# A Hyena branch on one Trainium2 core: where norm, bias and gate are applied, and when the gate is loaded

**Profile.** One profiled execution on the slowest core, in us unless ns is written; L12 is line 12 of the kernel. 1 busy time (PEld: TensorE's weight loads), 2 busy tenths in 40 slices (PEclk: granted clock), 3 DMA queues, 4 the chain that ended last, 5 costly groups with the idle time before them and its releaser, 6 DMA issues. The chain is left out here.

```text
span 4243.7 us, 74670 instructions
## 1 busy us (share of the span) xinstructions
PE 4081.9 (96%) x29523; PEld 2547.0 (60%) x29523; DVE 2779.3 (65%) x4228; ACT 1212.5 (29%) x2579; POOL 1893.9 (45%) x1498
## 2 busy tenths in 40 slices
PE   6999999999999999999997999999999998999998
PEld 3455544444444444444446888876666665888887
DVE  5677755542457768896725666657676776678776
ACT  4112211111211211111114555555555653010000
POOL 1322233333233343333329989944454554344442
PEclk8999999999999999999998999999999999999999
DMA  8233222223243442425247789847776877746542
GB/s 288 69 97 103 83 81 90 80 100 105 86 159 93 112 122 78 130 80 157 95 141 200 215 241 269 217 119 221 223 228 213 244 227 250 247 159 208 189 147 102
DMA packets 519332, 665.16 MB, mean 157 GB/s; under 512 B 122048, under 2 KB 412808, under 8 KB 508364
## 3 DMA queue, kind: packets, MB, share of 16 engines
q1 hardware_dynamic: 472090, 530.36, 40.9%
q0 software_dynamic: 26448, 104.86, 7.8%
q10 hardware_dynamic: 20450, 25.17, 1.7%
HBM read 442.75 MB, written 217.53 MB: 156 GB/s over the span
## 5 line engine op out<-in xcount | busy, mean ns | idle before, releaser
L1534 PE MATMUL proj_b<-shared_S,proj_tw 128*128 128x512 f32 x1920 | 848.1, 593 | 0.0
L1534 PEld LDWEIGHTS proj_b<-shared_S,proj_tw 128*128 128x128 f32 x1920 | 360.4, 190 | 432.6 <-issue 431.9
L1534 PE MATMUL proj_b<-shared_A,shared_wt 128*128 128x512 f32 x1280 | 576.9, 593 | 7.2 <-PEq L159 6.6
L863 POOL TENSOR_TENSOR proj_tw<-shared_wt 128x512 f32<-128x512 f32 x80 | 114.7, 1434 | 882.6 <-PE proj_b L1534 822.6
L1534 PEld LDWEIGHTS proj_b<-shared_A,shared_wt 128*128 128x128 f32 x1280 | 243.6, 190 | 311.5 <-issue 311.1
L1534 PE MATMUL proj_b<-shared_A,proj_tw 128*128 128x512 f32 x640 | 287.9, 592 | 3.1 <-DVE proj_u L1176 3.1
L1534 PE MATMUL proj_b<-shared_S,shared_wt 128*128 128x512 f32 x640 | 290.1, 596 | 0.0
L1079 ACT ACTIVATE proj_v<-proj_b 128x512 f32<-128x512 f32 x80 | 47.8, 597 | 662.4 <-PE proj_b L1534 662.4
L1171 DVE TENSOR_TENSOR proj_u<-proj_b,proj_u 128x512 f32<-128x512 f32 x80 | 55.2, 691 | 274.9 <-PE proj_b L1534 274.7
L1898 DVE SCALAR_TENSOR_TENSOR delta_la<-delta_kkq,bridge_region,delta_wm 128x256 f32<-128x256 f32 (+1 forms) x288 | 121.6, 464 | 172.9 <-PE delta_kkq L1998 172.9
L1534 PEld LDWEIGHTS proj_b<-shared_A,proj_tw 128*128 128x128 f32 x640 | 121.4, 190 | 156.9 <-issue 149.5
(11 more groups left out here) (409 smaller groups left out, 9116.9 us busy)
## 6 DMA issues: line engine op xcount, KB each, us to landing
shared_wt<-in_w_in_dram POOLq DMA_DIRECT2D x80, 1024.0 KB, 6.1
scratch_bounce_f<-tail_first SPq DMA_DIRECT2D x128, 256.0 KB, 4.3
bridge_region<-scratch_bounce_f SPq DMA_DIRECT2D x32, 1024.0 KB, 7.8
scratch_bounce_i<-fft_yi SPq DMA_DIRECT2D x64, 512.0 KB, 3.4
fft_second<-scratch_bounce_i SPq DMA_DIRECT2D x32, 1024.0 KB, 8.3
scratch_hy<-shared_hA SPq DMA_DIRECT2D x48, 512.0 KB, 2.6
delta_ring<-scratch_NV SPq DMA_DIRECT2D x96, 256.0 KB, 4.1
delta_ring<-scratch_KQ SPq DMA_DIRECT2D x88, 256.0 KB, 4.3
```

Source lines behind the costliest of these rows:

```text
L863: pool.tensor_tensor(T3, w[:, hi, second], w[:, lo, second], ALU.subtract).then_inc(combined, 1)
L1534: last = pe.matmul(bank[:, :], weights[:, k, :], aa[operand][:, k, :], start=(k == 0), stop=(k == KH - 1))
```

**Old kernel.**

| what | value |
|---|---|
| time before, median of 3 runs | 4249.71 us (4247.92 to 4253.87) |
| the profiled execution | 4245.79 us, span 4243.7 us |
| PE busy | 4081.9 us (96%) |
| DVE busy | 2779.3 us (65%) |
| ACT busy | 1212.5 us (29%) |
| POOL busy | 1893.9 us (45%) |
| clock granted to TensorE, mean | 0.986 of full |

**Computes.**

```python
full = full * lax.rsqrt(jnp.sum(full * full, axis=0, keepdims=True) + EPS)
hf = jnp.fft.rfft(full, axis=0)

def long_conv(u, hf, bias):
    seqlen = u.shape[1]
    uf = jnp.fft.rfft(u, n=2 * seqlen, axis=1)
    y = jnp.fft.irfft(uf * hf[None], n=2 * seqlen, axis=1)[:, :seqlen]
    return y + u * bias

def hyena(p, lp, rows, row_len):
    ...
    z = x1 * long_conv(v, hf[:, 0], bias[0])
    z = x2 * long_conv(z, hf[:, 1], bias[1])
    return z * jax.nn.silu(p['z_b'].astype(f32))
```

**Change tried.** VectorE makes the output in three operations instead of two, the first two in place in PSUM: times the norm, plus the data, times the gate, into the data's buffer. GpSimd makes one pass, data times bias, in place of three. The gate's four loads move from the head of a step to behind the fourth filter read, in the loop over h, and wait only for the outputs of the step before. The waits on `gated` and `z_done` become waits on `weighted`, on the emptied banks and on `shaped`.

```diff
@@ -2150,7 +2150,7 @@
         f_in, f_written = [kit.sem("f_in0"), kit.sem("f_in1")], kit.sem("f_written")
         i_written, o_in = [kit.sem("i_written0"), kit.sem("i_written1")], [kit.sem(f"o_in{c}") for c in range(4)]
         decayed, cleared, squared, added = (kit.sem(x) for x in ("decayed", "cleared", "squared", "added"))
-        rooted, normed, gated, z_done, y_stored = (kit.sem(x) for x in ("rooted", "normed", "gated", "z_done", "y_stored"))
+        rooted, normed, weighted, shaped, y_stored = (kit.sem(x) for x in ("rooted", "normed", "weighted", "shaped", "y_stored"))
 
         def wait(eng, sem, value):
 
@@ -2201,6 +2201,15 @@
                             for back in range(2):
                                 dst = T["bounce_f"][t % 2, back:P:2, 4 * c:4 * c + 4, r, :]
                                 sp.dma_start(dst, ya[64 * r:64 * r + 64, 4 * c:4 * c + 4, back, :]).then_inc(f_written, 16)
+
+                def gate_loads(t):
+                    cb, o = t // 2, t % 2
+                    if t:
+                        read(sp, "O", t - 1, N2 // 2 - 1)
+                    for b in range(2):
+                        src = T["hy"][KT + 2 * cb + b] if o == 0 else T["zb"][2 * cb + b]
+                        for e in range(2):
+                            sp.dma_start(ga[64 * e:64 * e + 64, b, :, :], src[e:N1:2, :, :]).then_inc(ga_in, 16)
 
                 def filter_read(t, c):
                     if c >= 2:
@@ -2224,12 +2233,7 @@
                         read(sp, "Z", cb - 1, 7)
                         sp.dma_start(T["yT"][2 * cb - 2:2 * cb, :, :].rearrange("h p t -> p h t"), yt).then_inc(y_stored, 16)
                         sp.wait_ge(y_stored, 16 * cb)
-                    wait(sp, z_done, PAIR * t)
-                    for b in range(2):
-                        src = T["hy"][KT + 2 * cb + b] if o == 0 else T["zb"][2 * cb + b]
-                        for e in range(2):
-                            sp.dma_start(ga[64 * e:64 * e + 64, b, :, :], src[e:N1:2, :, :]).then_inc(ga_in, 16)
-                    wait(sp, gated, 3 * t)
+                    wait(sp, weighted, t)
                     sp.dma_start(bias[:, :], T["hy_bias"][0][o:o + 1, cb * CB:(cb + 1) * CB].broadcast_to([P, CB])).then_inc(bias_in, 16)
                     if t == STEPS - 1:
                         epsq, _, _, dng = tail_norm(L)
@@ -2243,6 +2247,8 @@
                         sp.dma_start(by_four(T["bounce_i"][t % 2], h, 4), yi[:, 4 * (h % 2):4 * (h % 2) + 4, :]).then_inc(i_written[h % 2], 16)
                         if h in (0, 2):
                             filter_read(t, h // 2 + 2)
+                        if h == 2:
+                            gate_loads(t)
                     for i in range(2):
                         sp.wait_ge(i_written[i], 64 * (t + 1))
                     for c in range(4):
@@ -2365,7 +2371,8 @@
                         empty_data(t, 3)
                         empty_turn(t, 0)
                         ready(act, "S", t, 0)
-                        wait(act, gated, 3 * t)
+                        if t:
+                            read(act, "O", t - 1, N2 // 2 - 1)
                         act.activation(norm[:, :], bank("S", t, 0)[:, 0:CB], ACT.Sqrt, bias=eps[:, 0:1]).then_inc(emptied["act"], 1)
                         for h in range(PAIR):
                             empty_data_spectrum(t, h)
@@ -2392,17 +2399,13 @@
                             pool.wait_ge(added, t * 2 * PAIR + n)
                             pool.tensor_tensor(acc[:, :], acc[:, :], sq[:, n % 2, :], ALU.add).then_inc(added, 1)
 
-                def gating(t):
+                def weighting(t):
                     data = u[:, block_of(t), :, :, :]
-                    over = lambda row: row[:, :].rearrange("p (b c) -> p b c", b=2).unsqueeze(2).broadcast_to([P, 2, N2, P])
+                    over = bias[:, :].rearrange("p (b c) -> p b c", b=2).unsqueeze(2).broadcast_to([P, 2, N2, P])
                     ready(pool, "D", t, N2 - 1)
-                    pool.wait_ge(ga_in, 64 * (t + 1))
-                    pool.tensor_tensor(data, data, ga[:, :, :, :], ALU.mult).then_inc(gated, 1)
                     pool.wait_ge(bias_in, 16 * (t + 1))
-                    pool.wait_ge(gated, 3 * t + 1)
-                    pool.tensor_tensor(data, data, over(bias), ALU.mult).then_inc(gated, 1)
-                    pool.wait_ge(normed, t + 1)
-                    pool.tensor_tensor(ga[:, :, :, :], ga[:, :, :, :], over(norm), ALU.mult).then_inc(gated, 1)
+                    pool.tensor_tensor(data, data, over, ALU.mult).then_inc(weighted, 1)
+
                 def merge_weights():
                     last = STEPS - 1
                     ready(pool, "D", last, N2 - 1)
@@ -2429,7 +2432,7 @@
                 for t in range(STEPS):
                     if t == STEPS - 1:
                         merge_weights()
-                    gating(t)
+                    weighting(t)
                     if t + 1 < STEPS:
                         sums(t + 1)
                 merge_operands()
@@ -2479,15 +2482,22 @@
                         dve.tensor_copy(yc[:, :, :, n, :].rearrange("p b k r -> p b r k"), bank("D", t, n)[:, :].rearrange("p (b r k) -> p b r k", b=2, r=2)).then_inc(emptied["dve"], 1)
 
                 def outputs(t, c):
+                    over = norm[:, :].rearrange("p (b c) -> p b c", b=2).unsqueeze(2).broadcast_to([P, 2, 2, P])
                     for n in (2 * c, 2 * c + 1):
                         if n == 0:
-                            dve.wait_ge(gated, 3 * t + 3)
+                            dve.wait_ge(weighted, t + 1)
+                            dve.wait_ge(normed, t + 1)
+                            dve.wait_ge(ga_in, 64 * (t + 1))
                         ready(dve, "O", t, n)
-                        gate = ga[:, :, 2 * n:2 * n + 2, :].rearrange("p b m c -> p b (m c)")
-                        data = u[:, block_of(t), :, 2 * n:2 * n + 2, :].rearrange("p b m c -> p b (m c)")
-                        dve.tensor_tensor(gate, halves(bank("O", t, n)), gate, ALU.mult).then_inc(emptied["dve"], 1)
-                        read(dve, "O", t, n)
-                        dve.tensor_tensor(data, gate, data, ALU.add).then_inc(z_done, 1)
+                        place = (slice(None), slice(None), slice(2 * n, 2 * n + 2), slice(None))
+                        out = bank("O", t, n)[:, :].rearrange("p (b m c) -> p b m c", b=2, m=2)
+                        data = u[:, block_of(t), :, 2 * n:2 * n + 2, :]
+                        done = 2 * (PAIR * t + n)
+                        dve.tensor_tensor(out, out, over, ALU.mult).then_inc(shaped, 1)
+                        dve.wait_ge(shaped, done + 1)
+                        dve.tensor_tensor(out, out, data, ALU.add).then_inc(shaped, 1)
+                        dve.wait_ge(shaped, done + 2)
+                        dve.tensor_tensor(data, out, ga[place], ALU.mult).then_inc(emptied["dve"], 1)
 
                 def empty_out(cb):
                     for n in range(1, 8, 2):
@@ -2633,7 +2643,7 @@
                     if c == 0:
                         pe.wait_ge(u_in, 64 * (t // 2 + 1))
                     if t % 2:
-                        pe.wait_ge(z_done, PAIR * (t - 1) + 2 * c + 2)
+                        read(pe, "O", t - 1, 2 * c + 1)
                     for n in range(4 * c, 4 * c + 4):
                         b = take("D", t, n)
                         for h in range(2):
@@ -2718,7 +2728,7 @@
                             last.then_inc(filled, 1)
 
                 def results(cb):
-                    pe.wait_ge(z_done, 2 * PAIR * (cb + 1))
+                    read(pe, "O", 2 * cb + 1, N2 // 2 - 1)
                     for n in range(8):
                         b = take("Z", cb, n)
                         for m in range(4):
```

**Predicted.** TensorE was taken to set the time while the Hyena steps run. Delayed write, credit, late rounds and end summed as 8 x (4.5 - 3 + 0.2) + 2, given as about +14 us, to 4264 us; 8 in 10 between 4238 and 4284.

**After the run.** The edit cost 1.2% of the run time.

| what | before | after |
|---|---|---|
| time, median of 4 runs each | 4250.66 us (4247.92 to 4253.87) | 4302.8 us (4300.06 to 4306.61) |
| ratio | | 1.0123, 95% interval 1.0111 to 1.0134 |
| profiled execution | 4245.79 us, span 4243.7 | 4302.49 us, span 4300.5 |
| POOL busy | 1893.9 us | 1749.7 us |
| DVE busy | 2779.3 us | 2817.9 us |

The change makes the kernel 52 us slower, 1.2%. The prediction had the direction, and 4264 us with a range up to 4284.

The account below looks back on a forecast made before the run.

Parts of the forecast that it names:

- GpSimd's relief buys nothing: GpSimd loses two of three passes of 8.9 us, but nobody waited for it, so no time is gained.
- VectorE's third operation fits: In a TensorE round of about 6.9 us, VectorE's work grows from about 5.0 to 6.4 us and still fits.
- late rounds: VectorE rounds that finish late in a Hyena step: about 0.5 us a step in words, 0.2 in the sum.
- 2 us at the end: Last step, no data products between outputs: VectorE, 2.2 us per bank against TensorE's 1.7, falls behind, costing 2 us.
- The delayed write: The h = 3 bounce write queues behind the gate's 2.1 MB; ScalarE waits for its buffer, 4 to 5 us a step lost.
- the landing time: The write of h = 3, issued at 3082.89, would land near 3095; ScalarE wants its buffer again at 3090.45.
- The credit for the old place: Moving the gate's load from the step's head may remove TensorE's 3.47 us issue gap: 1 to 3 us a step back.
- The other side: Writes pass the loads or loads find a free queue, issue gaps vanish: 8 x 2 us faster, 4234 us; over 0.2% faster: 0.18.

**Why the prediction was right in direction and wrong in size.**

**The main cause.** The 52 us are the gate's loads in their new place. With these four loads alone put back at the head of the step, and all else left changed, the kernel takes 4249.05 us against 4248.8 us of the kernel before (ratio 1.000, interval 0.999 to 1.001). In the new place 2.1 MB of gate stand between a filter read of 1.05 MB and the write of the inverse of h = 3, the fourth of eight in a step. That write lands 13.2 to 15.3 us after it is issued, where it had taken 4.0 to 5.7 us. In step t = 2 it is 14.7 us, and ScalarE, which needs its buffer again after 6.7 us, waits 8.0 us there. In all eight steps it waits 68.0 us, where it had waited 4.5 us in all. TensorE works from what ScalarE copies and stands with it: its wait for these copies grew from 10.4 to 43.4 us. Behind the wait its granted clock is lower (0.50 in the 2.9 us after it in step t = 2, where it had been 1.00), and its busy time for the same matmuls grew by 19.0 us.

**GpSimd's relief buys nothing: right, as far as the runs go.** It does 144 us less (1893.9 to 1749.7 us busy), and the kernel with this relief and VectorE's added work, but the loads in their old place, takes what it took before. The two weren't run apart.

**VectorE's third operation fits: right, and the time it was charged with did not show.** The forecast put 0.2 us a step into its sum for late rounds (0.5 in its text) and 2 us at the end, where the outputs run without data products between them; it counted 16 PSUM banks there, and there are 8. Operations in place in PSUM took 0.70 us, and VectorE still had 0.5 us idle in a round. The stretches that hold the rounds were in no step more than 0.01 us longer than before. At the end, from the last reads of the inverse to the last store of the branch, 39.4 us passed against 39.3 before. There TensorE stands twice in the kernel after, 2.78 us for VectorE's last output and then 5.20 us:

```profile
3653.41 1.73 PEld L2735 LDWEIGHTS fft_b<-tail_ident,tail_u 128*128 128x128 f32 x16 [2.78 <-DVE tail_u L2500]
3660.34 3.28 PEld L2735 LDWEIGHTS fft_b<-tail_ident,tail_u 128*128 128x128 f32 x16 [5.20 <-DVE tail_first L2546]
```

Before, it did not stand at the first of these places, and longer at the second, so VectorE's lag fell into a wait that was there already:

```profile
3607.77 3.09 PEld L2725 LDWEIGHTS fft_b<-tail_ident,tail_u 128*128 128x128 f32 x16 [8.93 <-DVE tail_first L2536]
```

**The delayed write: right in mechanism, wrong in size. This is the step that failed.** The prediction had the write land 12 us after its issue and ScalarE waiting from 7.6 us on, and so put 4.5 us a step into its sum. In step t = 2 it was 14.7 and 6.7 us, and the wait 8.5 us a step in the mean. The step that failed is the landing time: it counted the gate's 2.1 MB and left out the filter read's 1.05 MB, issued 0.5 us ahead of them and landed only 9.2 us after its issue, 5.4 us after the write was issued. From the write's issue to its landing the DMA engines were 0.99 busy and moved 3.7 MB at 252 GB/s: what was left of the filter read and of the gate, the write itself, and a part of the write behind it. The price of a wait was off too. Of 8.5 us, 1.6 us had been idle before, while the lower clock and the issue gaps came on top. All in all the stretch from this write on grew by 67.0 us, 8.4 us a step where 4.5 were forecast. The lower clock had no term in the prediction.

**The credit for the old place: too large.** TensorE's issue gap of 3.47 us, which ended in the moment the gate had landed, was taken as the old price of the loads and 3 us a step were credited. The stretch ahead of the new place did shrink, but by 12.4 us in eight steps, 1.6 us a step; a gap of 3 us or more had stood there only in two of them (3.47 and 3.01 us). And gaps of 2.9 to 4.7 us turned up behind the loads' new place in six of the eight steps. What makes these gaps isn't shown by the profile; that they go with a burst of loads is seen in both kernels.

**The sum redone.** The forecast's own terms, 8 x (4.5 - 3 + 0.2) + 2, give 15.6 us and not 14. With the two stretches as measured, 67.0 lost and 12.4 won back, and nothing for VectorE and GpSimd, it is 54.6 us; measured 52.1 us.

**The other side.** The forecast's strongest way to a faster kernel was that the writes pass the loads. They did not. With the loads on GpSimd's queue, so that the write no longer stood behind them in its own, it still landed 13.5 to 15.2 us after its issue, and the kernel took 4298.13 us. In three steps TensorE also waited up to 8.4 us for the filter read. With half of the loads moved it took 4261.5 us (+0.26%), and with the four loads spread one by one behind four writes 4251.66 us (+0.12%). What counts here is the size of the burst around a transfer that somebody waits for.

**What to carry to other kernels.**

A large load that nobody needs soon is not free where the queue looks idle: list the transfers that are issued in the next few microseconds, and for each the time until its buffer or data is needed, and add up all bytes around it, those just issued included, whichever engine issues them. If the sum at the measured rate is above that time, cut the load into pieces between the transfers (here +3 us and not +52); another issuing engine did not help here. Of a new wait, take off the idle time that the engine had at that place before you count it as lost, and add what TensorE loses at a lower clock behind it: 19.0 of 56.8 us here.

**What the runs showed of the hardware that was not expected.**

- A write of 0.5 MB landed no earlier when 2.1 MB of loads went out from another queue at the same moment instead of ahead of it on its own (13.5 to 15.2 us after its issue, and 13.2 to 15.3 us). The kernel's time was nearly the same (4298.13 and 4302.8 us), and in three of eight steps a read of 1.05 MB came late too.
- TensorE has gaps that the profile puts down to issue, 2.9 to 4.7 us long, behind bursts of 2.1 MB, in the old place (3.47 and 3.01 us) as in the new one (2.92 to 4.72 us in six of eight steps). Spread over four pieces the longest such gap was 2.53 us.
- After TensorE had stood several microseconds for ScalarE, its granted clock fell from 1.00 to 0.50 (2.4 to 1.2 GHz), and eight matmuls took 1.11 us instead of 0.66. In step t = 2 it was back at 1.00 some 6 us later. Over the kernel the same matmuls took 19.0 us more.
- An elementwise VectorE operation on 128x512 floats that reads and writes the same PSUM bank took 0.70 us in the mean, hardly longer than one from PSUM to SBUF (0.69 us).
